# Output projection by column chunks instead of token tiles, in a fused retention, attention and MoE layer

**Profiler page.** The page is one execution under the profiler, slowest core; times in us unless marked ns, Lnnn a source line. Parts: engine busy times, 40 slices in busy tenths (PEclk is TensorE's granted clock), DMA queues, the critical chain, the costliest instruction groups (busy, mean ns, idle before and its releaser), DMA issues.

```text
span 1481.6 us, 18837 instructions
## 1 busy us (share of the span) xinstructions
PE 1421.5 (96%) x6942; PEld 780.8 (53%) x6942; DVE 504.8 (34%) x1042; ACT 360.1 (24%) x721; POOL 61.4 (4%) x37
## 2 busy tenths in 40 slices
PE   4789999999999999999999999999999999999996
PEld 1668777887778764444444444444444443344332
DVE  2685433654667731211221221121121122112212
ACT  2653455344553331101100110110110011001100
POOL 0112030203000000000000000000000000000000
PEclk8899999999999999999999999999999999999999
DMA  9633113153677989999999999999999999999996
GB/s 371 231 114 114 57 58 114 57 186 124 253 269 256 348 334 418 420 421 421 422 422 422 422 422 422 422 422 422 422 421 422 421 422 422 422 422 422 421 421 276
DMA packets 91567, 491.78 MB, mean 332 GB/s; under 512 B 9408, under 2 KB 10048, under 8 KB 39264
## 3 DMA queue, kind: packets, MB, share of 16 engines
q1 hardware_dynamic: 91520, 491.15, 81.9%
HBM read 490.07 MB, written 1.05 MB: 331 GB/s over the span
## 4 chain that ended last, share of the span: by engine, by line
PE 75%; SPq 9%; DMA 9%; DVE 4%; ACT 2%; issue 2%; DVEq 0%; ACTq 0%
PE bank L1599 23%; PE bank L1610 11%; SPq L570 9%; PE bank L1345 7%; PE bank L1347 7%; PE bank L1346 7%; PE bank L1589 6%; DMA wx<-in_w_exp_in 5%; PE bank L1639 3%; DMA wx<-in_w_exp_out 2%; PE bank L1497 2%; PE bank L1404 2%; PE bank L1621 2%; DVE wl L852 1%; PE bank L1485 1%
## 5 line engine op out<-in xcount | busy, mean ns | idle before, releaser
L1599 PE MATMUL bank<-wx,xg 128*64 128x512 f32 x2048 | 470.5, 598 | 10.1 <-DMA wx<-in_w_exp_in 7.2
L1599 PEld LDWEIGHTS bank<-wx,xg 128*64 128x64 f32 x2048 | 137.8, 136 | 285.7 <-issue 268.0
L1610 PE MATMUL bank<-wx,act_t 128*64 128x512 f32 x1024 | 232.5, 596 | 1.1 <-DMA wx<-in_w_exp_out 1.1
L1345 PE MATMUL bank<-wh,hH 128*128 128x512 f32 x416 | 173.3, 417 | 6.4 <-DVE hL L929 3.9
L825 ACT ACTIVATE a_sb<-bank 128x512 f32<-128x512 f32 x32 | 19.1, 597 | 635.0 <-PE bank L1599 635.0
L1347 PE MATMUL bank<-wh,hL 128*128 128x512 f32 x416 | 163.6, 393 | 0.0
L1346 PE MATMUL bank<-wl,hH 128*128 128x512 f32 x416 | 163.3, 393 | 0.0
L1610 PEld LDWEIGHTS bank<-wx,act_t 128*64 128x64 f32 x1024 | 70.5, 137 | 133.7 <-issue 125.1
L852 DVE TENSOR_TENSOR wl<-raw,wh 128x2048 fp32r<-128x2048 f32 x54 | 123.0, 2314 | 47.2 <-ACT wh L600 47.1
L1275 DVE COPY a_sb<-bank 128x512 f32<-128x512 f32 x32 | 22.1, 692 | 339.2 <-PE bank L1599 339.2
L1589 PEld LDWEIGHTS bank<-onehot,u 128*128 128x128 f32 x992 | 113.1, 192 | 25.1 <-issue 25.1
(11 more groups left out here) (226 smaller groups left out, 1136.2 us busy)
## 6 DMA issues: line engine op xcount, KB each, us to landing
wx<-in_w_exp_in SPq DMA_DIRECT2D x256, 1024.0 KB, 25.9
wx<-in_w_exp_out SPq DMA_DIRECT2D x128, 1024.0 KB, 26.2
raw<-in_w_in SPq DMA_DIRECT2D x38, 1024.0 KB, 7.4
raw<-in_w_ada SPq DMA_DIRECT2D x24, 1024.0 KB, 7.1
raw<-in_w_ret_o SPq DMA_DIRECT2D x8, 1024.0 KB, 8.8
raw<-in_w_attn_o SPq DMA_DIRECT2D x4, 1024.0 KB, 9.1
raw<-in_w_out SPq DMA_DIRECT2D x4, 1024.0 KB, 7.3
rows<-in_x SPq DMA_DIRECT2D x1, 1024.0 KB, 5.1
```

Source lines behind the costliest of these rows:

```text
L1345: pe.matmul(ps[:], hi, wh[wslot][:, kk, :], start=start, stop=False)
L1599: last = pe.matmul(banks[4 + c][half * HALF:(half + 1) * HALF, :], xg[:, k, :], wx[slot_of(m)][:, half * FF + c * CW:half * FF + (c + 1) * ...
L1610: last = pe.matmul(banks[6][half * HALF:(half + 1) * HALF, :], act_t[:, 2 * c + s, :], wx[slot_of(m)][:, s * D + half * CW:s * D + (half + ...
```

**Old kernel.**

| | before |
|---|---|
| time, median of 3 | 1484.42 us (1483.7 to 1489.86) |
| profiled execution, time | 1483.46 us |
| profiled execution, span | 1481.6 us |
| TensorE busy | 1421.5 us (96%) |
| VectorE busy | 504.8 us (34%) |
| ScalarE busy | 360.1 us (24%) |
| granted TensorE clock, mean | 0.989 |
| HBM read | 490.07 MB |

**Reference program.**

```python
# y: merged branches (256 x 1024); g1, sh2, sc2, g2: rows of the modulation
x = x + g1 * (y @ w_out[i])
h = rms_norm(x, norm2[i]) * (1 + sc2) + sh2
logits = (h @ w_router).astype(jnp.float32) + b_router      # 256 x 32
top_v, top_i = lax.top_k(logits, 4)
wts = jax.nn.softmax(top_v, axis=-1)
comb = jnp.sum(one_hot(top_i, 32) * wts[..., None], axis=1)
for e in range(32):                                          # a scan in the reference
    a = h @ w1[e] + b1[e]                                    # w1[e]: 1024 x 2048
    gate, up = jnp.minimum(a[:, :1024], 7.0), jnp.clip(a[:, 1024:], -7.0, 7.0)
    acc += comb[:, e][:, None] * ((gate * jax.nn.sigmoid(1.702 * gate) * (up + 1)) @ w2[e] + b2[e])
x = x + g2 * acc
```

**Patch.** The order of the four output tiles goes from (column 0, token tile 2), (1, 2), (0, 3), (1, 3) to (0, 2), (0, 3), (1, 2), (1, 3). The transposes, logits and ranks are placed anew: the transposes of column chunk 0 stand in the middle of tile (1, 2), that of chunk 1, token tile 0, in the middle of (1, 3), and both logits and both ranks stand behind all four product tiles. The first gather's part of token tile 0 moves from right behind the last product tile to just ahead of that of token tile 1. One modulation row (`ada` 7) moves ahead of the last product tile. The waits are renumbered.

```diff
-    plan += [(("out", 0, 2), "dve"), (("yT", 1, 1), "dve"), (("out", 1, 2), "dve")]
-    plan += [(("uT", 0, 0), "act"), (("uT", 0, 1), "act"), (("out", 0, 3), "dve"), (("logits", 0), "dve")]
-    plan += [(("uT", 1, 0), "act"), (("rank", 0), "dve"), (("out", 1, 3), "dve")]
-    plan += [(("uT", 1, 1), "act"), (("logits", 1), "dve"), (("ada", 6), "act"), (("rank", 1), "dve"), (("ada", 7), "act")]
+    plan += [(("out", 0, 2), "dve"), (("yT", 1, 1), "dve"), (("out", 0, 3), "dve")]
+    plan += [(("uT", 0, 0), "act"), (("uT", 1, 0), "act"), (("out", 1, 2), "dve"), (("ada", 7), "act")]
+    plan += [(("uT", 0, 1), "act"), (("out", 1, 3), "dve"), (("logits", 0), "dve")]
+    plan += [(("uT", 1, 1), "act"), (("logits", 1), "dve"), (("ada", 6), "act"), (("rank", 0), "dve"), (("rank", 1), "dve")]
...
-BETWEEN = {("out", 0, 3): [("uT", 0, 0), ("uT", 0, 1)], ("out", 1, 3): [("uT", 1, 0), ("rank", 0)]}
+BETWEEN = {("out", 1, 2): [("uT", 0, 0), ("uT", 1, 0)], ("out", 1, 3): [("uT", 0, 1)]}
...
-                    act.wait_ge(x1_ready, 2 * t + c + 1)
-                    act.wait_ge(squares, 4 + 2 * RH + 2 * t + c)
+                    act.wait_ge(x1_ready, 2 * c + t + 1)
+                    act.wait_ge(squares, 4 + 2 * RH + 2 * c + t)
...
-                dve.wait_ge(squares, 4 + 2 * RH + 2 * t + 1)
+                dve.wait_ge(squares, 4 + 2 * RH + t + 1)
...
-                dve.wait_ge(squares, 4 + 2 * RH + 2 * t + 2)
+                dve.wait_ge(squares, 4 + 2 * RH + 2 + t + 1)
...
-                    dve.wait_ge(x1_ready, 2 * t + col + 1)
+                    dve.wait_ge(x1_ready, 2 * col + t + 1)
...
-                    pe.wait_ge(u_ready, 2 * t + j + 1)
+                    pe.wait_ge(u_ready, 2 * j + t + 1)
...
-                    was_read(pe, PLAN[max(n for n in range(TILE_AT[("out", 1, 3)]) if n % 8 == 7)][0])
+                    was_read(pe, PLAN[max(n for n in range(len(PLAN)) if n % 8 == 7)][0])
...
-                    if name == ("out", 1, 3):
-                        first_gather(0)
...
                     else:
+                        first_gather(0)
                         first_gather(1)
```

**After the run.** Change in run time: +0.75%.

| | before | after |
|---|---|---|
| time, median of 22 | 1486.51 us (1483.7 to 1500.15) | 1498.08 us (1495.8 to 1503.15) |
| ratio, 95% interval | | 1.0075 (1.006 to 1.0089) |
| profiled execution, span | 1481.6 us | 1494.3 us |
| granted TensorE clock, mean | 0.989 | 0.983 |
| start of the expert blocks | 545.31 us | 556.76 us |

The change makes the kernel 0.75% slower, 11.6 us by the medians. The forecast was 1488.8 us, +4.5 us, with a range up to 1493.

A forecast was written before the change was run, and what follows sets the result against it. The prediction took the expert weight stream, at its limit and fed by TensorE's slot releases, as the bound. No gain from chunk 0 and experts 4.7 us later summed to +4.5 us: 1488.8 us, range 1484.5 to 1493.

The forecast's parts named there:

- the wait: Ahead of the second product tile TensorE idles 4.3 us, until VectorE has written the last low half of y.
- what bounds the kernel: The expert weight stream sets the end: from 1000 us DMA moves 422 GB/s and late TensorE waits on expert weights.
- a late start is not absorbed: First experts' blocks free slots just in time; releases 4.7 us later cannot be won back by a stream at its limit.
- the dip at 590 us: Stream at 336 and 369 GB/s at 590 to 593 us; releases 4.7 us later make it a hole of that size.
- what follows a wait of TensorE: Second product tile after the 4.3 us idle: chunk 0 was to end near 525.4 us.
- the price of the router steps in one run: Behind the last product: start moves to 538.6 us, extra logits and first gather join, experts start near 550, 4.7 us later.
- the earlier release of chunk 0: Chunk 0 ends near 525.4 instead of 527.6 us, shortening the DMA hole by 2 us; a later 3 us hole cancels it.
- The overlap that was taken off the router steps: Behind the last product: 9.8 us plus logits 1.6 and gather 1.9, "less what overlaps", giving experts near 550 us.
- the step from 4.7 to 4.5 us: Experts were to start 4.7 us later, yet the sum for the kernel's time was given as +4.5 us.

**Why the prediction was wrong.**

The main cause of the measured 0.75%: the weight stream of the experts, which already ran at its limit of 422 GB/s, gets its slots later, since TensorE begins the experts 11.45 us later (556.76 us for 545.31) and works through the first two of them slower. Most of this is TensorE at half clock, a term that the prediction put at nothing: it let the work behind the wait, and the run of router steps, go at full speed. It had the experts 4.7 us later; of the 6.75 us that it lacked, 6.4 are half clock in the traces.

**Where the time goes.** In the traces of the two kernels the request for the 33rd expert block, which waits until TensorE has finished with the 15th, moved from 588.15 to 602.40 us, 14.25 us. Five terms make it up:

| term | us | from |
|---|---|---|
| wait for the low half of y | 4.3 | 4.26 us idle ahead of the second product tile |
| half clock in the second product tile | 2.5 | 8.1 us for 5.6 |
| half clock in the router steps and first gather | 3.9 | 15.55 us for the 11.6 that nearly the same steps took at full clock |
| half clock among the first expert blocks | 2.8 | two stretches: 8.34 us for 7.02, and 8.57 for 7.09 |
| order of the steps, rest | 0.8 | 11.6 us for 9.96 behind the products, less 0.9 ahead of their end |

Half clock is 9.2 of the 14.25 us, and 6.4 of the 11.45 us up to the first expert block. This split comes from the traces. By the times, the wait for y together with the half clock behind it is worth 6 to 7 us (1490.62 us without the wait), and holding the clock in the router steps some 4 us more (1486.61 us); the two parts of the first were not separated by time. With throwaway matmuls in both places of the changed kernel the clock held up to the experts and the kernel took 1494.12 us (ratio 1.0031, interval 0.999 to 1.0071), though it had a half-clock stretch at 588 us. The spans of the two executions differ by 12.7 us, the medians by 11.6.

**Right: what bounds the kernel, and that a late start is not absorbed.** The forecast said that the first two experts release slots just in time, and that later releases turn the dip at 590 us into a hole. With 25 throwaway matmuls (results overwritten, 21.7 us in all) put ahead of the first expert of the old kernel, and nothing else changed, the experts started 20.7 us later and the time rose by 20.7 us (1509.54 us; by the interval, 11 to 30 us). Over all eight kernels that were traced, the span ends between 891.9 and 893.6 us behind that one request, wherever the request lies (588.15 to 616.32 us, counted from the start of each span). What was lost there can't be made up, because the stream has no rate in reserve; that is also why the chain of waits, which names TensorE for 73% of the span, misleads here.

**Right: the wait.** TensorE was to idle ahead of the second product tile until VectorE had written the low half of y. Forecast 4.3 us, measured 4.26. With the transposes of y moved ahead of the first product tile, so that the wait didn't arise, the kernel took 1490.62 us, a ratio of 1.0031 instead of 1.0075.

**Wrong: what follows a wait of TensorE.** The forecast counted the wait as 4.3 us of lost time and let the second tile run at its old speed, ending near 525.4 us; it ended near 528. The granted clock fell from 1.00 to 0.50 after TensorE had stood still for about 2.8 us, and was at 0.50 until 525. With 18 throwaway matmuls in the wait it stayed at 1.00 and the last product ended 2.5 us earlier, counted from the transposes of y. The time of that kernel, 1496.93 us (ratio 1.0072, interval 1.0042 to 1.0102), does not show the 2.5 us. The granted clock reads 1.00 or 0.50, and between them only in a stretch that holds a switch (0.63 from 518 to 520 us). The Trainium skill, "TensorE: Matmul & The Clock Gate", Part 1, gives the same two levels, 2.4 and 1.2 GHz; the traces agree.

**Wrong: the price of the router steps in one run.** The forecast gave the stretch behind the last product 11.6 us (from 538.4 us to experts near 550); it took 15.55. Between the last product and the fall of the clock, 4.6 us later, TensorE ran two sets of 16 matmul records of 32 columns, four transposes, and one wait of 0.6 us. In the kernel before, the same stretch had one set of logits, with a half of the gather in place of the other, and it ran at 1.00. Three further kernels had the new run of steps without anything added: the clock fell in all of them, 4 to 5 us behind the last product, with the wait for y filled or absent, and in either product order. With throwaway matmuls of 512 and 256 columns in the waits among the steps it did not fall: 11.6 us instead of 16.1, and a time of 1486.61 us, ratio 1.0005 (0.9982 to 1.0028), where without them it was 1.0031 (1.0003 to 1.006); both of these kernels had no wait for y. With the old product order and only the router steps moved behind the products the ratio was 1.0036 (1.0019 to 1.0053), so this half of the change costs about 5 us by itself. What in the run of steps brings the fall, the small matmuls or the short waits, was not separated: the added matmuls changed both. The Trainium skill, "TensorE: Matmul & The Clock Gate", section "A second HAM failure mode: psum-queue depth-cycling", tells of another kernel, with bf16 matmuls of 512 columns, in which frequent short idle times between groups of matmuls make the clock swing between its levels. The trace agrees in so far as the clock fell with no idle time above 0.6 us; but it fell once and stayed down for 13.5 us.

**Wrong: the earlier release of chunk 0**, forecast as 2 us sooner and then given back, came to nothing at all: chunk 0 ended at 528.05 us instead of 527.36, and chunk 1 at 541.21 instead of 535.35 (forecast 538.4). The idle stretch of the stream between them was forecast as some 3 us and is there (25 and 8 GB/s from 540 to 542 us).

**In the sum.** The overlap that was taken off the router steps (9.8, 1.6 and 1.9 us behind 538.6 us would give 551.9, not 550) was not derived, nor was the step from 4.7 to 4.5 us; at full clock and with nearly these steps, the traces show 5.1 us (4.3 for the wait, 0.8 for the rest).

**Left open.** Whether the fall among the first expert blocks at 580 us belongs to the change or to the chance of one execution: it wasn't isolated. The clock fell at that place, the wait of 1.5 us ahead of expert 1, in the changed kernel and in the one with only the router steps moved; in two kernels it fell 12 us later in the program, and in the other four, the kernel before among them, at neither place. So the 2.8 us of that row of the table, of which 1.5 are from this fall, are not shown to be an effect of the change in every execution. The medians don't decide it, because the kernel before has executions with half clock too (below). Of the 22 executions of the changed kernel, the one with this trace was the second fastest (1496.13 us, the fastest 1495.8), and none had a mean granted clock above its 0.983.

**What to carry to other kernels.**

Price a wait of TensorE, or a run of tiny matmuls with short waits, at more than its own length: read the granted clock behind similar places, and add the work that follows at half speed. When a stream at its bandwidth limit is fed by the releases of a compute engine, look for the one place where it is fed just in time; what delays that place goes into the end one for one, however much slack shows later. Steps with little work for TensorE are best kept between dense ones, as the kernel before had them; failing that, throwaway matmuls in their waits can buy back more than they cost: here they took the stretch from 16.1 to 11.6 us.

**What the runs showed of the hardware.**

- A half-clock stretch need not end soon when the work returns. After the wait it lasted 6.8 us (518.5 to 525.3), but after the router steps 13.5 us, and with the wait filled or removed about 17 us (548 to 565 and 540 to 557), though TensorE was busy 15.4 of 16 us. One such stretch (600 to 617 us, in the kernel with 25 throwaway matmuls ahead of the experts) fell into matmuls without any gap.
- In two kernels (both places filled, and 25 throwaway matmuls ahead of the experts) the clock fell at 588 and at 600 us, in both within the eight bias matmul records of expert 1, whose contraction has 32 rows; in the kernel before, the same eight ran at full clock in 3.70 us. What decides it was not found.
- Identical code ahead of the change reached the transposes of y at 500.7 to 506.4 us in eight executions. The three latest had half-clock stretches ahead of it: from 440 to 448 us in those at 505.9 and 506.4, and near 497 us in that at 502.8. One execution is therefore good to a few microseconds only, and traces of different kernels are best aligned at a common instruction.
- The time follows the granted clock from execution to execution, in the kernel before as well. Of 25 of its executions, the twelve with a mean granted clock of 0.989 or more took 1482.7 to 1485.6 us, and the four at 0.977 to 0.978 took 1499.3 to 1500.6. The changed kernel's 22 lay at 0.979 to 0.983 and 1495.8 to 1503.15 us.
- The weight stream held 421 to 423 GB/s for 800 us. The Trainium skill, "DMA: Bandwidth & Descriptors", section "Where 436 GB/s comes from", puts the ceiling of the path into SBUF at 435 GB/s, and one core's share of HBM, which it says binds for reads from HBM, at about 358. Here, with one core running, the measured rate decides: 3% below the first and 18% above the second.
